# Input projection of a hybrid decoder layer: from a stage of its own into the attention stage, pair by pair

## The chip, the cores and the metric

The kernel runs on all 8 cores of one Trainium2 chip. Each core computes one of the eight sequences of the batch; the cores exchange nothing. The metric is the device time of the slowest core in microseconds (us).

## What is computed

One post-norm decoder layer. A single projection makes queries, keys and values for two mixers, whose outputs are joined, projected, normalised, and sent through a gated MLP with a causal depthwise convolution.

```
S, D, DFF = 4096, 1024, 2816
proj = h @ w_in                                   # (8, 4096, 2304)
qa, ka, va, qb, kb, vb = split(proj)              # 512,128,128,512,512,512 columns
oa = rms_norm(mixer_a(qa, ka, va, sinks), g_a)    # window 128, 8 heads on 2 key heads, ALiBi
ob = rms_norm(mixer_b(qb, kb, vb), g_b)           # 8 heads; dilations 1, 4, 16, merged by denominators
h  = layer_norm(ALPHA * h + concat(oa, ob) @ w_o)
u  = causal_dwconv(h @ w_up, conv_w, conv_b)
h  = layer_norm(ALPHA * h + (gelu(u[..., :DFF]) * u[..., DFF:]) @ w_down)
```

## The kernel before

The program is written out by hand: `Prog` keeps one list of operations for each engine, in the order in which the Python code emits them, and turns the reads and writes of each operation into semaphore waits. Each engine runs its list strictly in order. DMAs that convert f32 to bf16 are issued by POOL, plain ones by SP; each of the two queues keeps its order. `P.barrier()` makes every engine wait for all that came before.

There are three stages.

The first (lines 261 to 294) is the projection. POOL loads the whole of `w_in` (converted) and one tile of 512 tokens of x at a time into `xb`; behind each tile it also queues the conversion of one eighth of `w_up` and `w_down` into DRAM copies in bf16, and once that of `w_o`. For each tile PE runs 18 column chunks of 8 matmuls; ACT and DVE evict them in turn into `pj`, and SP writes `pj` to `projT_d` in DRAM.

The second (lines 296 to 454) is attention. It loops over 8 pairs of heads. Pairs 0 to 3 belong to mixer A and share one k and v; pairs 4 to 7 belong to mixer B and have three patterns each (r = 1, 4, 16, which is also the stride with which q, k and v are read). `issue_loads` fetches q, k, v of the next pair from `projT_d`. For each pattern PE transposes v in four groups through the one buffer `bt`, which DVE copies into `vaug` (line 362). Then come 32 blocks: `emit_scores(i)` (two score matmuls into one of two bank pairs, an exponential on ACT, and the mask with the ALiBi factor), and `emit_pv(i - 2)` (two or four output matmuls into one of three banks, which DVE copies or adds into `acc32`). The mask is put on in one of two ways: in 3 blocks of 5 two more matmuls put a bias into the bank first (`use_bias`, line 385), in the other 2 DVE multiplies the exponentials by a table. After the last pattern the pair is normalised (line 440) in 8 chunks of 1024 tokens: Ln and Exp on ACT, through two buffers each of `lnl` and `rec`, and a multiply on DVE into one of two `oT`, which SP stores to `accT_d`.

The third (from line 456) does the rest: output projection, norms, MLP. It reads `accT_d`, x and the converted weights.

PE's matmuls all go through the helper at line 198, ACT's through 207, DVE's and POOL's two-operand ones through 211, copies through 225, DMAs through 194; the transposes stand at line 367.

Of the kernel before, what the change touches and what calls it, by code (L numbers as in the profile page):

```python
# [164 lines left out]
def build_nc(upto="C", debug=False):  # L165
# [64 lines left out]
    with ExitStack() as es0:  # L230
# [30 lines left out]
        t_proj = [Tok() for _ in range(18)]  # L261
        with ExitStack() as esA:
            w_in_bf = sb(esA, "w_in_bf", [128, 8, 2304], BF16)
            xb = [sb(esA, f"xb{i}", [128, 8, TT], BF16) for i in range(2)]
            pj = [sb(esA, f"pj{i}", [128, 18, TT], BF16) for i in range(2)]
            t_win = [Tok() for _ in range(8)]
            t_xb = [Tok(), Tok()]
            t_pj = [Tok(), Tok()]
            dma("pool", xb[0][:], xT_v[:, :, 0:TT], "xb0", writes=[t_xb[0]])
            for kc in range(8):  # L270
                dma("pool", w_in_bf[:, kc, :], w_in_v[:, kc, :], f"win{kc}", writes=[t_win[kc]])
            dma("pool", xb[1][:], xT_v[:, :, TT:2 * TT], "xb1", writes=[t_xb[1]])
            for tti in range(NTT):
                b = tti % 2
                if 1 <= tti and tti + 1 < NTT:
                    nb_ = (tti + 1) % 2
                    dma("pool", xb[nb_][:], xT_v[:, :, (tti + 1) * TT:(tti + 2) * TT], f"xb{nb_}", writes=[t_xb[nb_]])
                dma("pool", wup_d[:, tti, :], w_up_v[:, tti, :], "wupc", writes=[t_wup[tti]])
                dma("pool", wdn_d[:, tti, :, :], w_down_v[:, :, tti * 128:(tti + 1) * 128], "wdnc", writes=[t_wdn])
                if tti == 0:  # L280
                    dma("pool", wo_d, w_o_v, "woc", writes=[t_wod])
                for c0 in range(0, 18, 2):
                    for kc in range(8):
                        for c in (c0, c0 + 1):
# [528 lines left out]
```

How the kernel before makes its waits and increments, by code:

```python
            def run(e, engine):  # L127
                waited = {}
                for o in self.ops[e]:
                    for d in o.deps:
                        s, v = d.signal
                        k = id(s)
                        if waited.get(k, 0) < v:
                            engine.wait_ge(s, v)
                            waited[k] = v
                    if o.fn is None:
                        continue
                    inst = o.fn(engine)
                    if o.is_dma:
                        inst.then_inc(o.signal[0], 16)
                    elif o.needed:
                        inst.then_inc(o.signal[0], 1)
```

## Time and profile before

| | |
|---|---|
| time, median of 2 runs | 2798.64 us (2746.97 and 2850.32) |
| time of the profiled execution | 2743.31 us |
| its span, slowest core | 2741.7 us (cores 2734.4 to 2741.7) |
| PE busy | 2009.1 us, 73% |
| DVE busy | 1436.7 us, 52% |
| ACT busy | 1234.6 us, 45% |
| POOL busy | 339.8 us, 12% |
| mean granted clock of TensorE | 0.836 |

The clock is given as a share of full speed (2.4 GHz); 0.50 is the lower of its two levels, 1.2 GHz, and numbers between come from a stretch with both. A busy PE is not PE at its peak. The busy shares are means over stages that differ, so they have to be read by stage.

### The profile page before, as it was taken

To read this page: it belongs to the slowest core of one execution; us is meant where nothing else is said; L and a number is where in the kernel's file an instruction comes from. 1 tells how busy PE (TensorE), PEld (TensorE's weight loads), DVE (VectorE), ACT (ScalarE), POOL (GpSimd) and SP (SyncE) were. 2 spreads that over 40 slices of the span, in tenths; PEclk is the share of its full clock that TensorE was granted. 3 is DMA by queue.
4 is the path that set the end of the run, shared out by engine and by line. 5 is a ranking of instruction groups with operands and counts; after the bars stand their busy time and mean duration, and the time that the engine had idled before them with its cause. 6 is when DMAs were issued, how large, how long until landed. Compare 5 with 4: busy or idle time off the path is not lost.

```text
span 2741.7 us, 35046 instructions; the slowest of 8 cores (2734.4 to 2741.7 us)
## 1 busy us (share of the span) xinstructions
PE 2009.1 (73%) x10099; PEld 897.1 (33%) x10224; DVE 1436.7 (52%) x3032; ACT 1234.6 (45%) x1892; POOL 339.8 (12%) x353
## 2 busy tenths in 40 slices
PE   4788925468686867477787786786787786786895
PEld 1333413234343433123233332332332332332332
DVE  0111115556565666265556655655755755755753
ACT  0111117664645465355445535535435535435443
POOL 1000010000000000012111211211211211211321
PEclk9999967677666676688898898998998998998998
DMA  9999960130101000422333432522522532432433
GB/s 136 152 144 139 146 160 32 49 106 1 63 1 62 1 16 1 156 85 85 121 109 94 150 99 83 160 88 83 170 93 69 170 94 83 158 106 68 153 104 118
DMA packets 182536, 267.68 MB, mean 98 GB/s; under 512 B 29264, under 2 KB 154320, under 8 KB 177872
## 3 DMA queue, kind: packets, MB, share of 16 engines
q1 hardware_dynamic: 132544, 165.81, 19.7%
q0 software_dynamic: 49808, 99.63, 18.8%
q8 instruction: 90, 1.47, 0.2%
q14 instruction: 94, 0.77, 0.1%
HBM read 258.06 MB, written 63.44 MB: 117 GB/s over the span
## 4 chain that ended last, share of the span: by engine, by line
PE 45%; ACT 20%; issue 14%; DVE 10%; DMA 9%; another core or an unknown queue 1%; POOL 1%; ACTq 0%; DVEq 0%; SPq 0%; POOLq 0%
PE pall L198 44%; DMA sb_xb<-xT 5%; ACT sb_yg L207 3%; ACT sb_sq L207 3%; ACT sb_yv L207 3%; DVE sb_tmpA L211 3%; ACT sb_rec L207 2%; ACT sb_at L207 2%; ACT sb_h L207 2%; DVE sb_yg L216 2%; PE bt L367 2%; ACT sb_lnl L207 2%; DVE sb_yv L216 2%; ACT sb_stA L207 1%; DMA sb_epair<-etab 1%
## 5 line engine op out<-in xcount | busy, mean ns | idle before, releaser
L198 PE MATMUL pall<-sb_h1b,sb_wu 128*128 128x512 bf16 x2764 | 692.7, 406 | 176.9 <-DVE sb_uh L225 149.6
L216 DVE SCALAR_TENSOR_TENSOR sb_yg<-pall,sb_cst,sb_yg 128x511 f32<-128x511 f32 x352 | 261.9, 744 | 472.2 <-ACT sb_yg L207 425.5
L198 PEld LDWEIGHTS pall<-sb_h1b,sb_wu 128*128 128x128 bf16 x2816 | 287.7, 103 | 568.3 <-issue 284.6
L207 ACT ACTIVATE sb_pt<-pall 128x512 bf16<-128x512 f32 (+1 forms) x512 | 279.9, 560 | 324.3 <-PE pall L198 319.4
L211 POOL TENSOR_TENSOR sb_gT<-sb_yg,sb_yv 128x512 bf16<-128x512 f32 x176 | 232.0, 1318 | 1269.8 <-ACT sb_yg L207 1017.4
L198 PE MATMUL pall<-sb_gT,sb_wd 128*128 128x512 bf16 x1379 | 332.5, 396 | 63.7 <-DVE sb_yg L216 27.2
L198 PE MATMUL pall<-sb_xb,sb_w_in_bf 128*128 128x512 bf16 x1129 | 263.3, 392 | 80.2 <-DMA sb_w_in_bf<-w_in 36.3
L207 ACT ACTIVATE sb_yg<-sb_yg 128x512 f32<-128x512 f32 x176 | 110.8, 630 | 419.1 <-DVE sb_yg L216 418.8
L216 DVE SCALAR_TENSOR_TENSOR sb_yv<-pall,sb_cst,sb_yv 128x511 f32<-128x511 f32 x352 | 260.3, 739 | 0.2 <-issue 0.2
L198 PE MATMUL pall<-sb_pt,sb_vaug 128*128 128x128 bf16 x1872 | 222.3, 246 | 3.9 <-DVE sb_pt L211 3.1
L198 PEld LDWEIGHTS pall<-sb_gT,sb_wd 128*128 128x128 bf16 x1408 | 141.4, 101 | 247.3 <-issue 99.5
L367 PE MATMUL bt<-sb_ident,sb_vT 128*128 128x128 bf16 x512 | 55.7, 274 | 210.8 <-DVE sb_vaug L225 179.1
L207 ACT ACTIVATE sb_yg<-pall,sb_cst 128x512 f32<-128x512 f32 x176 | 134.8, 766 | 162.9 <-PE pall L198 160.7
L225 DVE CAST sb_pj<-pall 128x512 bf16<-128x512 f32 x72 | 49.6, 691 | 292.5 <-PE pall L198 255.6
L198 PE MATMUL pall<-sb_qT,sb_kT 64*128 64x256 bf16 (+1 forms) x1024 | 194.2, 382 | 0.0
L198 PEld LDWEIGHTS pall<-sb_xb,sb_w_in_bf 128*128 128x128 bf16 x1152 | 114.4, 100 | 228.6 <-issue 102.9
L207 ACT ACTIVATE sb_pj<-pall 128x512 bf16<-128x512 f32 x72 | 42.8, 597 | 296.5 <-PE pall L198 259.0
L211 DVE TENSOR_TENSOR sb_acc<-pall,sb_acc 128x256 f32<-128x256 f32 x256 | 148.2, 610 | 39.9 <-PE pall L198 39.5
L207 ACT ACTIVATE sb_h<-sb_tmpA,sb_cst 128x512 f32<-128x512 f32 x128 | 100.2, 806 | 134.9 <-DVE sb_tmpA L211 134.9
L198 PE MATMUL pall<-sb_epair,sb_ident 128*128 128x256 bf16 (+1 forms) x608 | 137.5, 316 | 23.8 <-DMA sb_epair<-etab 13.8
L198 PEld LDWEIGHTS pall<-sb_pt,sb_vaug 128*128 128x128 bf16 x1872 | 120.4, 106 | 104.7 <-issue 77.7
L198 PE MATMUL pall<-sb_at,sb_wo_bf 128*128 128x512 bf16 x501 | 132.8, 391 | 22.4 <-DVE sb_at L216 20.6
(57 smaller groups left out, 1940.5 us busy)
## 6 DMA issues: line engine op xcount, KB each, us to landing
sb_wu<-wup_d SPq DMA_DIRECT2D x88, 1024.0 KB, 5.6
sb_wd<-wdn_d POOLq DMA_DIRECT2D x64, 704.0 KB, 4.5
projT_d<-sb_pj SPq DMA_DIRECT2D x8, 2304.0 KB, 37.7
sb_x<-xT SPq DMA_DIRECT2D x64, 256.0 KB, 7.1
yT<-sb_h POOLq DMA_DIRECT2D x64, 256.0 KB, 7.5
wup_d<-w_up POOLq DMA_DIRECT2D x8, 1408.0 KB, 54.5
sb_xb<-xT POOLq DMA_DIRECT2D x8, 1024.0 KB, 42.9
sb_qT<-projT_d SPq DMA_DIRECT2D x8, 1024.0 KB, 9.0
```

What stands on the lines that cost most here:

```text
L198: e.matmul(o, lhsT=l, rhs=r, start=s, stop=t), reads, writes)
L207: return e.activation(out=o, in_=i, func=fn, **kw)
L211: return P.op(eng, lambda e, o=out, a=in0, b=in1, p=op: e.tensor_tensor(out=o, in0=a, in1=b, op=p), reads, writes)
L216: e.scalar_tensor_tensor(out=o, in0=a, scalar=s, in1=b, op0=p0, op1=p1), reads, writes)
L225: return P.op(eng, lambda e, o=out, i=in_: e.tensor_copy(out=o, in_=i), reads, writes)
L367: a=vT[ki][:, st:st + r * 127 + 1:r]: e.transpose(o, a, ident[:]),
```

## The change

The first stage and `projT_d` go. x stays in the core as a whole (`xTb`, 8 tiles, converted), and so do three buffers `wq` for the columns of `w_in` that one pair needs; the host puts the columns into the order of the pairs. `proj_units(p)` makes the projection of pair p in units of 8 matmuls and one eviction, always on ACT, straight into `qT`, `kT`, `vT`. Pair 0 is projected ahead of the loop (24 units). During pair p the units of pair p + 1 are taken one by one from a list `pending`, after the scores of every `pend_every`-th block: 8 units on 32 blocks for pairs 1 to 3, 24 on 32 blocks for pair 4 (one after each of the first 24), and 24 on 96 for pairs 5 to 7. They use bank 6, so the output matmuls keep banks 4 and 5.

The conversions of `w_up`, `w_down` and `w_o` are queued one eighth at a pair. The slice of weights for pair p + 2 stands ahead of them, and waits until its buffer has been read.

To make room, the tables are halved and `use_bias` is off, so that DVE multiplies in every block; `vaug`, `lnl` and `oT` are single, `rec` is gone, and `oT` holds half a sequence. The normalisation runs in 16 chunks of 512, in two halves with a store each.

```
-            epair = sb(esB, "epair", [128, 32, 512], BF16)
+            epair = sb(esB, "epair", [128, 16, 512], BF16)
+            xTb = sb(esB, "xTb", [128, 8, S], BF16)
+            wq = [sb(esB, f"wq{i}", [128, 8, 384], BF16) for i in range(3)]
...
-            lnl = [sb(esB, f"lnl{i}", [128, 1024], F32) for i in range(2)]
-            rec = [sb(esB, f"rec{i}", [128, 1024], F32) for i in range(2)]
-            oT = [sb(esB, f"oT{i}", [128, S], BF16) for i in range(2)]
+            lnl = [sb(esB, f"lnl{i}", [128, 512], F32) for i in range(1)]
+            oT = [sb(esB, f"oT{i}", [128, S // 2], BF16) for i in range(1)]
...
+            issue_wq(0)
+            for tti in range(NTT):
+                dma("pool", xTb[:, :, tti * TT:(tti + 1) * TT], xT_v[:, :, tti * TT:(tti + 1) * TT], f"xb{tti}",
+                    writes=[t_xb[tti]])
+                if tti == 1:
+                    issue_wq(1)
+            for h4 in range(4):
                 dma("pool", epair[:, 4 * h4:4 * h4 + 4, :], etab_d[:, 4 * h4:4 * h4 + 4, :], "etab", writes=[t_ep])
...
+                def u(ci, tti):
+                    def f():
+                        bk = bank_list[pseq[0] % len(bank_list)]
+                        pseq[0] += 1
+                        dst, tdst = dests[ci]
+                        for kc in range(8):
+                            mm(banks[bk][:, :], wb[:, kc, ci * 128:(ci + 1) * 128], xTb[:, kc, tti * TT:(tti + 1) * TT],
+                               kc == 0, kc == 7, reads=[twb, t_xb[tti]], writes=[tbk[bk]])
+                        cp("act", dst[:, tti * TT:(tti + 1) * TT], banks[bk][:, :], reads=[tbk[bk]], writes=[tdst])
+                    return f
...
+            for u_ in proj_units(0, [2, 3, 4, 5, 6]):
+                u_()
...
+                pending = proj_units(p + 1, [6]) if p + 1 < 8 else []
+                if p + 2 < 8:
+                    issue_wq(p + 2)
+                dma("pool", wup_d[:, p, :], w_up_v[:, p, :], "wupc", writes=[t_wup[p]])
+                dma("pool", wdn_d[:, p, :, :], w_down_v[:, :, p * 128:(p + 1) * 128], "wdnc", writes=[t_wdn])
+                if p == 0:
+                    dma("pool", wo_d, w_o_v, "woc", writes=[t_wod])
+                nblk_total = 32 if p < 4 else 96
+                pend_every = max(1, nblk_total // len(pending)) if pending else 0
...
-                        use_bias = (bi % 5) in (0, 2, 4)
+                        use_bias = False
...
-                        obk = 4 + (oseq % 3)
+                        obk = 4 + (oseq % 2)
...
                             emit_scores(i)
+                            blk_count[0] += 1
+                            if pending and blk_count[0] % pend_every == 0:
+                                pending.pop(0)()
                         if i - LOOK >= 0 and DBG_LEVEL >= 3:
                             emit_pv(i - LOOK, pi == 0)
...
+                for half_t in range(2):
+                    for h in range(0 if not SKIP_NORM else 2, 2):
+                        for c8 in range(4):
...
+                            act(lnl[0][0:64, :], acc32[64:128, h, sl], AF.Ln,
+                                reads=toks + [t_es], writes=[t_lnl[0]], bias=bias)
+                            act(lnl[0][0:64, :], lnl[0][0:64, :], AF.Exp, reads=[t_lnl[0]],
+                                writes=[t_lnl[0]], scale=-1.0)
+                            tt_("dve", oT[oi][h * 64:(h + 1) * 64, osl], acc32[0:64, h, sl], lnl[0][0:64, :], ALU.mult,
+                                reads=toks + [t_lnl[0]], writes=[t_oT[oi]])
+                    dma("sp", accT_d[p][:, half_t * (S // 2):(half_t + 1) * (S // 2)], oT[oi][:], f"oT{oi}",
+                        reads=[t_oT[oi]], writes=[t_acc_d[p]])
```

The order of work on PE at the start of the first block loop, before. `sb_epair,sb_ident` is a bias pair, `sb_qT,sb_kT` scores, `sb_pt,sb_vaug` output matmuls:

```order
L198 MATMUL pall<-sb_xb,sb_w_in_bf 128x512 x1152
L367 MATMUL bt<-sb_ident,sb_vT 128x128 x32
L198 MATMUL pall<-sb_epair,sb_ident 128x256 x2
L198 MATMUL pall<-sb_qT,sb_kT 128x256 x4
L198 MATMUL pall<-sb_epair,sb_ident 128x256 x2
L198 MATMUL pall<-sb_qT,sb_kT 128x256 x2
L198 MATMUL pall<-sb_pt,sb_vaug 128x128 x2
L198 MATMUL pall<-sb_qT,sb_kT 128x256 x2
L198 MATMUL pall<-sb_pt,sb_vaug 128x128 x4
```

And the same place in the changed kernel, where `sb_xTb,sb_wq` is a projection unit:

```order
L196 MATMUL pall<-sb_xTb,sb_wq 128x512 x192
L372 MATMUL bt<-sb_ident,sb_vT 128x128 x32
L196 MATMUL pall<-sb_qT,sb_kT 128x256 x6
L196 MATMUL pall<-sb_pt,sb_vaug 128x128 x2
L196 MATMUL pall<-sb_qT,sb_kT 128x256 x2
L196 MATMUL pall<-sb_xTb,sb_wq 128x512 x8
L196 MATMUL pall<-sb_pt,sb_vaug 128x128 x4
L196 MATMUL pall<-sb_qT,sb_kT 128x256 x2
L196 MATMUL pall<-sb_pt,sb_vaug 128x128 x4
```

Of 1152 projection matmuls 192 stay ahead of the transposes; the others stand in eights between the scores of one block and the output of the block two before, and the bias pairs are gone.

POOL's queue up to the first conversions, before, ...

```order
L194 DMA sb_xb<-xT 128x8x512
L194 DMA sb_w_in_bf<-w_in 128x2304 x8
L194 DMA sb_xb<-xT 128x8x512
L194 DMA wup_d<-w_up 128x5632
L194 DMA wdn_d<-w_down 128x22x128
L194 DMA wo_d<-w_o 1024x1x1024
```

... and in the changed kernel:

```order
L192 DMA sb_wq<-w_in 128x8x384
L192 DMA sb_xTb<-xT 128x8x512 x2
L192 DMA sb_wq<-w_in 128x8x128
L192 DMA sb_xTb<-xT 128x8x512 x6
L192 DMA sb_epair<-etab 128x2048 x4
L226 MEMSET sb_vaug 128x64x64
L192 DMA sb_wq<-w_in 128x8x128
L192 DMA wup_d<-w_up 128x5632
L192 DMA wdn_d<-w_down 128x22x128
L192 DMA wo_d<-w_o 1024x1x1024
```

All of x and the tables now stand ahead of the first conversion.

## Rows read from the trace of the kernel before

**Rows 1.** Stretches, one per stage: length, busy time by engine, PEclk, DMA share, GB/s.
```profile
0.00:344.40 344.40, 263.30 (x1129) 114.36 (x1152) 49.97 (x76) 44.26 (x74) 28.08 (x39) 0.95 1.06 143
344.40:396.90 52.50, 5.02 (x38) 3.36 (x38) 2.77 (x4) 0.00 (x0) 11.25 (x10) 0.53 0.89 206
396.90:1103.50 706.60, 496.42 (x3980) 264.30 (x3978) 432.80 (x844) 417.84 (x640) 0.00 (x0) 0.70 0.09 32
```

**Rows 2.** The chain of work in order of time: start, length, what.
```profile
53.12 10.74 PE pall L198 x49
358.73 37.05 DMA sb_epair<-etab
```

**Rows 3.** DMA issues: count, size of each, median us from issue to landing.
```profile
projT_d<-sb_pj SPq DMA_DIRECT2D x8, 2304.0 KB, 37.7
sb_xb<-xT POOLq DMA_DIRECT2D x8, 1024.0 KB, 42.9
accT_d<-sb_oT SPq DMA_DIRECT2D x8, 1024.0 KB, 4.6
```

**Rows 4.** A stretch inside the first stage, columns as in rows 1.
```profile
50.00:74.00 24.00, 23.47 (x108) 10.45 (x107) 4.67 (x8) 4.13 (x7) 0.00 (x0) 1.00 1.06 104
```

**Rows 5.** Order of time, a block loop of mixer A: start, length, instruction, idle before.
```profile
418.19 0.28 PE L198 MATMUL pall<-sb_qT,sb_kT 64*128 64x256 bf16 x2
418.41 0.40 PE L198 MATMUL pall<-sb_pt,sb_vaug 128*128 128x128 bf16 x4
...
418.77 0.38 PE L198 MATMUL pall<-sb_epair,sb_ident 128*128 128x256 bf16 x2
...
419.28 0.42 DVE L211 TENSOR_TENSOR sb_pt<-sb_pt,sb_epair 128x512 bf16<-128x512 bf16 x1 [0.35 <-ACT sb_pt L207]
...
419.47 0.60 ACT L207 ACTIVATE sb_pt<-pall 128x512 bf16<-128x512 f32 x1 [0.29 <-PE pall L198]
...
419.62 0.75 DVE L225 COPY sb_acc<-pall 128x256 f32<-128x256 f32 x2
```

**Rows 6.** Order of time, normalisation of pair 0: its first chunk and last multiply.
```profile
421.13 1.15 ACT L207 ACTIVATE sb_lnl<-sb_acc,sb_es_sb 64x1024 f32<-64x1024 f32 x1
...
422.37 1.06 ACT L207 ACTIVATE sb_rec<-sb_lnl 64x1024 f32<-64x1024 f32 x1
...
423.53 1.22 DVE L211 TENSOR_TENSOR sb_oT<-sb_acc,sb_rec 64x1024 bf16<-64x1024 f32 x1 [1.02 <-ACT sb_rec L207]
...
440.08 1.22 DVE L211 TENSOR_TENSOR sb_oT<-sb_acc,sb_rec 64x1024 bf16<-64x1024 f32 x1 [1.16 <-ACT sb_rec L207]
```

**Rows 7.** Groups by shape, third stage: busy us, mean ns | idle before.
```profile
L207 ACT ACTIVATE sb_stA<-sb_stA 128x512 f32<-128x512 f32 x32 | 20.1, 629 | 3.2 <-ACT sb_stA L207 0.4
L207 ACT ACTIVATE sb_stA<-sb_stA,sb_epsl 128x512 f32<-128x512 f32 x16 | 11.5, 721 | 4.5 <-DVE sb_stA L216 4.3
L211 DVE TENSOR_TENSOR sb_tmpA<-sb_tmpA,sb_stA 128x512 f32<-128x512 f32 x128 | 86.4, 714 | 0.0
```

**Rows 8.** Block loops of pair 1, and strides 4 and 16 of pair 4.
```profile
448.00:471.00 23.00, 22.34 (x206) 11.86 (x204) 14.68 (x39) 17.07 (x30) 0.00 (x0) 0.88 0.01 2
634.00:659.00 25.00, 24.81 (x214) 12.66 (x213) 21.20 (x43) 16.98 (x31) 0.00 (x0) 0.92 0.01 2
667.00:701.00 34.00, 33.39 (x190) 15.46 (x188) 20.40 (x41) 15.54 (x32) 0.00 (x0) 0.50 0.00 1
```

**Rows 9.** Order of time, stride 4: scores, output, and accumulation.
```profile
642.88 0.40 PE L198 MATMUL pall<-sb_qT,sb_kT 64*128 64x256 bf16 x2
...
643.21 0.40 PE L198 MATMUL pall<-sb_pt,sb_vaug 128*128 128x128 bf16 x4
...
643.42 1.14 DVE L211 TENSOR_TENSOR sb_acc<-pall,sb_acc 128x256 f32<-128x256 f32 x2
```

**Rows 10.** Order of time, stride 16: scores of a first and of a last block.
```profile
683.56 0.66 PE L198 MATMUL pall<-sb_qT,sb_kT 64*128 64x256 bf16 x2
...
684.70 0.43 PE L198 MATMUL pall<-sb_qT,sb_kT 64*128 64x128 bf16 x2
```

More of the change, by code:

```diff
@@ L259, in build_nc @@
         mset("dve", epsl[:, 1:2], RMS_EPS, writes=[t_eps])
[L261 to L284, printed above, removed]
-                            bk = c % 4
-                            mm(banks[bk][:, :], w_in_bf[:, kc, c * 128:(c + 1) * 128], xb[b][:, kc, :],
-                               kc == 0, kc == 7, reads=[t_win[kc], t_xb[b]], writes=[tbk[bk]])
-                    for c in (c0, c0 + 1):
-                        bk = c % 4
-                        cp("act" if c % 2 == 0 else "dve", pj[b][:, c, :], banks[bk][:, :],
-                           reads=[tbk[bk]], writes=[t_pj[b]])
-                dma("sp", projT_v[:, :, tti * TT:(tti + 1) * TT], pj[b][:], f"pj{b}",
-                    reads=[t_pj[b]], writes=t_proj)
-        P.barrier()
         t_acc_d = [Tok() for _ in range(8)]
@@ L302, in build_nc @@
             vT = [sb(esB, f"vT{i}", [128, S], BF16) for i in range(2)]
[L303 removed]
+            vaug = [sb(esB, f"vaug{i}", [128, 32, 2, 128], BF16) for i in range(1)]
             acc32 = sb(esB, "acc32", [128, 2, S], F32)
@@ L341, in build_nc, with proj_units @@
-            issue_loads(PAIRS[0])
+            pseq = [0]
+            def proj_units(p, bank_list):
+                units = []
+                if p == 0 or p >= 4:
+                    ki = 0 if p < 4 else (p + 1) % 2
+                    dests = [(qT[p % 2], t_q[p % 2]), (kT[ki], t_k[ki]), (vT[ki], t_v[ki])]
+                else:
+                    dests = [(qT[p % 2], t_q[p % 2])]
+                wb = wq[p % 3]
+                twb = t_wq[p % 3]
+                def u(ci, tti):
[8 more added lines that the diff above has]
+                    return f
+                for tti in range(NTT):
+                    for ci in range(len(dests)):
+                        units.append(u(ci, tti))
+                return units
@@ L453, in build_nc @@
-                dma("sp", accT_d[p], oT[oi][:], f"oT{oi}", reads=[t_oT[oi]], writes=[t_acc_d[p]])
+                while pending:
+                    pending.pop(0)()
+                oi = 0
+                for half_t in range(2):
+                    for h in range(0 if not SKIP_NORM else 2, 2):
+                        head = (p + 4 * h) if p < 4 else 0
+                        for c8 in range(4):
+                            cc8 = half_t * 4 + c8
+                            sl = slice(cc8 * 512, (cc8 + 1) * 512)
+                            osl = slice(c8 * 512, (c8 + 1) * 512)
+                            toks = t_acc[cc8 * 4:(cc8 + 1) * 4]
+                            bias = es_sb[64:128, head:head + 1] if p < 4 else None
+                            act(lnl[0][0:64, :], acc32[64:128, h, sl], AF.Ln,
[6 more added lines that the diff above has]
+                        reads=[t_oT[oi]], writes=[t_acc_d[p]])
```

66 lines of the change are left out of this document (23 added, 43 removed).

## Prediction

> **What bounds the kernel now.** I read the stretches by stage first [rows 1]. From 0 to 344.4 us runs the projection: the DMA share is 1.06 at 143 GB/s, while PE is busy for 263 of 344 us at nearly full clock. The transfers bound it, not the matmuls. From 344.4 to 396.9 us PE works for 5 of 52.5 us: the kernel writes the last of `projT_d`, reads it back and fetches the tables; the chain of work shows the table transfer as its last piece [rows 2]. From 396.9 to 1103.5 us runs attention: the DMA share falls to 0.09, and PE, DVE and ACT are busy for 496, 433 and 418 of 707 us, so no engine is full and the stages follow one another. The remaining 1638 us (2741.7 less 1103.5) are code that the change leaves alone. The sum is made against the profiled execution: 2743.3 us for a span of 2741.7. That is 55 under the median of the two runs shown and 4 under the lower of them.
>
> Inside attention I then read instructions in order of time. In a block loop PE sets the pace: the scores hold it for 0.22 us until the output matmuls start, these for 0.36 until the bias pair, and that pair is 0.38 long [rows 5]. Then comes the normalisation of the pair, from the first Ln at 421.13 to the end of the last multiply at 441.30, 20.2 us, in which ACT and DVE alternate over two buffers and PE stands [rows 6]. Transposes (four groups, about 2 us each) precede every loop; they stay as they are.
>
> **Lead-in (gain).** The queue on POOL now carries, in this order, a weight slice of 0.79 MB (128x8x384 bf16), eight x tiles of 1024 KB [rows 3] with a second slice of 0.26 MB among them, and half the table, 2.10 MB: 11.53 MB until the first multiply, 9.44 until x is complete. At 143 GB/s [rows 1], from about 3 us on, x is there at 69 and the table at 84 us. A projection unit is 8 matmuls; 49 took 10.74 us [rows 2], so a unit is 1.75 us and the 24 units of pair 0 (42 us) lie behind the transfers but for the last three, 5.2 us. With the eviction (0.6) and four transpose groups (8) the loop begins at 84 to 86 instead of 396.9: **-311**. All the other conversions (w_up, w_down and w_o in bf16: 11.5 + 5.8 + 2.1 = 19.4 MB by their shapes) move under attention, where DMA had a share of 0.09. Bounds: at the 104 GB/s of [rows 4] the loop starts at 114 (-283); at the 206 GB/s of the gap [rows 1], with projection and transposes behind it, at 65 (-332).
>
> **Loops with one unit to four blocks** (pairs 0 to 2, and the three patterns of pairs 4 to 6). All blocks now take the DVE multiply, so the bias pairs go; a unit is put after every fourth scores, and its eviction is an extra ACT copy of 0.60. I walk one group from the end of a unit (0). ACT copies until about 0.75 (0.60, and some 0.15 for the hand-over), then does the exponential of the next block until 1.34; DVE multiplies from 1.42 (0.42) and can only then evict the previous output, which ends at 2.18 (0.42 and 0.33 for two in a row [rows 5]). There are now two output banks instead of three, so the second next output waits for that eviction: PE goes on at 2.2 with outputs (0.33), scores (0.22) and the next unit (1.75). Period 4.5 us, where PE's own work would be 4 x 0.57 + 1.75 = 4.0. Eight groups are 36 us, and 1.75 more for one unit at half clock after the idle normalisation: 37.5, against 24 now (23 [rows 8] and 1 of start-up). +13, six times: 78.
> With stride 4 the eviction adds into the accumulator at 0.57 instead of copying, and scores take 0.33 [rows 9]: the same walk gives 4.9, 41 us against 26: +15, three times: 45.
> With stride 16 scores take 0.66 and 0.43 [rows 10], less the 0.07 by which rows overlap. At full clock a group is 3.2 + 1.75 = 4.95, so 41 us; at half clock 3.7 + 3.5 = 7.2, so 58 us; now it is 35.5, at a granted clock of 0.50 throughout although PE counts 33.4 of 34 us busy [rows 8]. I take 42, because the unit is the very stream that ran at 1.00 in [rows 4]: +6.5, three times: 20. The other end is +22 each.
> Pair 3 must place 24 units into its first 24 blocks and has one bank for them. Each unit waits for the copy of the one before (0.17 + 0.60 + 0.05), so 2.57 a block: 62 us, 8 blocks at 0.87 and one slow unit, 70 against 24: +46.
> Pair 7 has no units. Its blocks are bound by the chain scores, exponential, multiply, eviction over two banks, 0.87 (stride 1), 1.0 (stride 4), and by DVE in stride 16: 28 + 32 + 30 against 24 + 26 + 35: +5.
> Loops: 78 + 45 + 20 + 46 + 5 = **+194**.
>
> **Normalisation.** 16 chunks of 512 replace 8 of 1024, and there is one buffer in place of two plus two: Ln, Exp and multiply now follow one another. A 512-column Ln is 0.72 with a bias operand, an Exp 0.63 [rows 7]; a DVE operation on two f32 operands of 512 is 0.71, where the multiply of 1024 now takes 1.22 [rows 6, 7]. Hand-overs are 0.09 and 0.10 [rows 6]. Together 2.2 us, and a little less where there is no bias operand; times 16 it is 35: +15 a pair, **+120**. PE, and behind it the next pair's transposes, wait for it whole, as they do now.
>
> **The half store.** The second half's first multiply waits until the first half's store has left the only `oT`. 1024 KB lands in 4.6 us [rows 3], so 512 KB lies between 2.3 and 4.6, less 1.4 for the Ln and Exp that run meanwhile: 2 us for pairs 4 to 7. In pairs 0 to 3 POOL's conversions for two pairs later are released by the last projection unit, hence just when the normalisation begins; at the rate of `projT_d` under such load (2304 KB in 37.7 [rows 3]) the store takes 8.4, a wait of 7. I take 4, since 2.95 MB are through in 20 us, about when the store starts. 4 x 2 + 4 x 4 = **+24** (8 to 40).
>
> **Sum.** -311 + 194 + 120 + 24 = +27, so **2770 us**.
>
> **Rivals.**
> Stride 16 stays at half clock (ends slower). Of the three loops shown the one at 0.50 is this one [rows 8]. Against it stand the dense units. It adds 3 x 16: 2818. It decides as soon as two of the three loops take 55 us or more.
> All loops with units stay at half clock: 54 us for 37 in twelve loops, and pair 3 at 24 x 4.3: about +245, 3015. The other two loops reached 0.88 and 0.92 with such gaps [rows 8], which speaks against it.
> The Trainium skill ("TensorE: Matmul & The Clock Gate", A second HAM failure mode: psum-queue depth-cycling) says that a PE which cycles through PSUM banks with short pauses may swing between both clocks; by it the time would be this rival's 3015, by the rows 2770; the 0.50 of the stride-16 loop agrees that a busy count alone doesn't hold the clock.
> The walk's waits don't come (faster): if the eviction is not late, a group costs PE's own 4.0, that is -4 in each of nine loops, and if no store is waited for another -24: 2710; with the lead at its lower bound 2689. DVE is free 0.7 us in each group, which speaks for some of it.
> The stores meet the conversions in full: 4 x 3 more, and a tail behind them in the next pair: 2785 to 2802.
> The x tiles come at 104 GB/s: 2798.
> Conversions starve: they are now issued while DVE runs bf16 multiplies. No stretch of the trace has both together. 19.4 MB have some 700 us before the last stage reads them, so it costs only below 28 GB/s, a fifth of [rows 1]; then the last stage starts late, by 100 us at 24 GB/s: 2870.
> The Trainium skill ("SBUF — State Buffer", SBUF: two separate sides) states that GpSimd can't write DMA descriptors while DVE holds the port they share; by that rule this rival would be the likely one, and no run here shows it so far.
>
> **Chances.** The sum as it stands 0.45; stride 16 at half clock 0.16; all at half clock 0.04; no waits 0.15; stores in full 0.10; slow x tiles 0.07; starved conversions 0.03. A measurement of this kernel can tell about 2% from no change, 2688 and 2798 here. Faster: a third of the no-wait case and the lead's lower bound, 0.07. Slower: both clock cases 0.20, starvation 0.03, half of the stores and a part of the slow tiles 0.07: 0.30. Within: 0.63. The range 2705 to 2850 leaves out the low end of the no-wait case (0.07), all loops at half clock, starvation, and two slow cases together (0.04): 0.18. The likeliest case alone would be 2740 to 2800.
>
> **What would show it.** First attention exponential at 84 to 90 us. Stretches of 36 to 39 us for loops of pairs 0 to 2, about 70 for pair 3, 41 for stride 4, and the granted clock above 0.8 in the stride-16 loops of pairs 4 to 6. 35 us from first Ln to last multiply, with one gap of 2 to 7 us in the middle that a store ends. The last stage 1638 us as before. I am wrong if the loops of pairs 4 to 6 take 55 us, if transposes begin to wait for `vT`, or if the x tiles finish past 90 us.

## The result, and the profile after

The changed kernel takes 2877.95 us, median of 13 runs; the kernel before took 2750.64 (median of 10) beside it. The ratio is 1.045, with a 95% interval of 1.043 to 1.048: slower by 4.5%, and outside the range of the prediction (2705 to 2850). The ratios leave out executions in which cores of a die showed a lower granted clock and a longer span than the others, and for a like reason (a lower clock on all eight cores) one kernel below, with no units in stride 16, is read from its second measurement.

The profiled execution took 2869.1 us (span 2867.6) against 2743.3 (2741.7), hence 126 more where 27 was forecast. By stage (length, busy time by engine, PEclk, DMA share, GB/s), to be read against [rows 1] (the first stretch now ends with the first attention exponential, the second with the last multiply of the normalisation):

```profile
0.00:101.68 101.68, 55.88 (x228) 23.24 (x228) 3.07 (x8) 15.82 (x26) 21.67 (x28) 0.90 1.07 135
101.68:1234.60 1132.92, 667.96 (x4332) 325.77 (x4332) 541.42 (x1213) 511.79 (x888) 14.74 (x16) 0.72 0.20 26
1234.60:2867.60 1633.00, 1249.64 (x5056) 513.79 (x5056) 953.04 (x2109) 772.58 (x1178) 299.55 (x304) 0.88 0.35 113
```

The projection stage is gone (101.7 in place of 396.9), the last stage is as before (1633 against 1638), and attention grew from 706.6 to 1132.9. Put on the prediction's terms (lengths between the first exponentials, first Lns and first `vaug` copies in order of time, before and after):

| term | before | after | change | forecast |
|---|---|---|---|---|
| first attention exponential at | 396.9 | 101.7 | -295 | -311 |
| loops, pairs 0 to 2 | 24.2, 24.3, 24.6 | 39.4, 38.7, 38.8 | +44 | +39 |
| loop, pair 3 | 24.2 | 72.2 | +48 | +46 |
| stride 1, pairs 4 to 6 | 25.7, 25.5, 25.2 | 39.7, 40.0, 39.9 | +43 | +39 |
| stride 4, pairs 4 to 6 | 27.3, 27.3, 28.0 | 43.7, 41.9, 41.9 | +45 | +45 |
| stride 16, pairs 4 to 6 | 35.5 each | 55.7, 54.3, 54.6 | +58 | +20 |
| pair 7, three loops | 89.4 | 92.0 | +3 | +5 |
| normalisation, pairs 0 to 3 | 20.2 each | 47.5, 46.3, 47.4, 59.0 | } +190 | } +144 |
| normalisation, pairs 4 to 7 | 19.5 | 36.9, 36.9, 36.9, 37.9 | | |
| transposes | | | -4 | 0 |
| last stage | 1638.2 | 1633.0 | -5 | 0 |

Three groups of rows carry the miss. The first are the last two x tiles on PE (start, length, instruction, idle before it):

```profile
75.48 5.34 PE L196 MATMUL pall<-sb_xTb,sb_wq 128*128 128x512 bf16 x24 [1.70 <-DMA sb_xTb<-xT]
86.14 7.80 PE L196 MATMUL pall<-sb_xTb,sb_wq 128*128 128x512 bf16 x24 [5.32 <-DMA sb_xTb<-xT]
```

The last x tile is there at 86 us, not at 69, and its three units take 7.8 us in place of 5.3. The second are pieces of the chain of work: the stores for which the second half of the normalisation waits, in pairs 0 and 3 and in pair 4, which has no conversion beside it:

```profile
159.68 11.57 DMA accT_d<-sb_oT
469.49 22.98 DMA accT_d<-sb_oT
684.20 2.59 DMA accT_d<-sb_oT
```

The third is a stretch of the stride-16 loop of pair 5 on PE, in order of time:

```profile
818.37 3.48 PE L196 MATMUL pall<-sb_xTb,sb_wq 128*128 128x512 bf16 x8
821.69 0.39 PE L196 MATMUL pall<-sb_pt,sb_vaug 128*128 128x128 bf16 x4
822.01 0.66 PE L196 MATMUL pall<-sb_qT,sb_kT 64*128 64x256 bf16 x2
...
825.12 3.52 PE L196 MATMUL pall<-sb_xTb,sb_wq 128*128 128x512 bf16 x8
```

and the same stretch cut at the units' edges (columns as in the first fence):

```profile
818.40:821.65 3.25, 3.25 (x10) 1.16 (x9) 1.01 (x3) 0.38 (x1) 0.00 (x0) 0.51 0.00 0
821.75:825.10 3.35, 2.99 (x21) 1.21 (x19) 2.25 (x6) 2.15 (x4) 0.00 (x0) 0.99 0.00 0
825.15:828.40 3.25, 3.25 (x10) 1.13 (x9) 1.00 (x3) 0.38 (x1) 0.00 (x0) 0.50 0.02 5
828.50:831.90 3.40, 3.03 (x21) 1.25 (x19) 2.23 (x6) 2.15 (x4) 0.00 (x0) 0.99 0.00 0
```

The granted clock swings in step with the group: half speed (1.2 GHz) exactly while the unit runs, the densest piece of all, and full speed (2.4 GHz) for the thin blocks behind it. A mean of 0.7 over the loop hides that the whole price falls on the unit, 3.5 us for 1.75.

### The profile page after: what moved, and what is told of

The parts are those of the page before. It is cut to its first block, busy times and chain, and to the rows that moved or that the text cites. A ratio compares the mean times of both kernels' runs of the same rounds, so it can differ in the third digit from the quotient of the medians.

```text
span 2867.6 us, 34638 instructions; the slowest of 8 cores (2841.6 to 2867.6 us)
## 1 busy us (share of the span) xinstructions
PE 1973.5 (69%) x9616; PEld 862.8 (30%) x9616; DVE 1497.5 (52%) x3328; ACT 1300.2 (45%) x2092; POOL 336.0 (12%) x348
## 4 chain that ended last, share of the span: by engine, by line
PE 42%; ACT 23%; issue 14%; DVE 13%; DMA 6%; POOL 1%; ACTq 0%; another core or an unknown queue 0%; DVEq 0%; SPq 0%; POOLq 0%
PE pall L196 40%; ACT sb_lnl L205 5%; DVE sb_oT L209 3%; ACT sb_yg L205 3%; ACT sb_yv L205 3%; ACT sb_sq L205 3%; DMA accT_d<-sb_oT 2%; ACT sb_at L205 2%; DVE sb_tmpA L209 2%; ACT sb_pt L205 2%; DVE sb_yg L214 2%; PE bt L372 2%; DVE sb_yv L214 2%; ACT sb_h L205 1%; DMA sb_wd<-wdn_d 1%
## 5 line engine op out<-in xcount | busy, mean ns | idle before, releaser
L196 PE MATMUL pall<-sb_h1b,sb_wu 128*128 128x512 bf16 x2816 | 700.9, 408 | 177.9 <-DVE sb_uh L223 160.5
L196 PE MATMUL pall<-sb_xTb,sb_wq 128*128 128x512 bf16 x1152 | 336.3, 448 | 51.6 <-DMA sb_xTb<-xT 41.9
L196 PE MATMUL pall<-sb_gT,sb_wd 128*128 128x512 bf16 x1408 | 328.6, 391 | 58.8 <-DMA sb_wd<-wdn_d 31.5
L209 DVE TENSOR_TENSOR sb_pt<-sb_pt,sb_epair 128x512 bf16<-128x512 bf16 (+1 forms) x512 | 204.0, 399 | 91.4 <-ACT sb_pt L205 85.3
L196 PE MATMUL pall<-sb_pt,sb_vaug 128*128 128x128 bf16 x1872 | 208.4, 237 | 60.8 <-DVE sb_acc L223 29.3
L209 DVE TENSOR_TENSOR sb_oT<-sb_acc,sb_lnl 64x512 bf16<-64x512 f32 x128 | 87.6, 684 | 252.6 <-ACT sb_lnl L205 183.0
L209 DVE TENSOR_TENSOR sb_acc<-pall,sb_acc 128x256 f32<-128x256 f32 x256 | 155.1, 608 | 101.1 <-PE pall L196 100.8
L196 PEld LDWEIGHTS pall<-sb_pt,sb_vaug 128*128 128x128 bf16 x1872 | 130.3, 104 | 186.7 <-issue 156.4
L196 PEld LDWEIGHTS pall<-sb_xTb,sb_wq 128*128 128x128 bf16 x1152 | 116.3, 110 | 219.8 <-issue 137.9
L223 DVE COPY sb_acc<-pall 128x256 f32<-128x256 f32 x256 | 106.7, 419 | 91.1 <-PE pall L196 90.7
L372 PEld LDWEIGHTS bt<-sb_ident,sb_vT 128*128 128x128 bf16 x512 | 44.3, 134 | 359.9 <-issue 359.9
## 6 DMA issues: line engine op xcount, KB each, us to landing
wup_d<-w_up POOLq DMA_DIRECT2D x8, 1408.0 KB, 39.9
```

Of the source, the lines that this page charges most:

```text
L196: e.matmul(o, lhsT=l, rhs=r, start=s, stop=t), reads, writes)
L209: return P.op(eng, lambda e, o=out, a=in0, b=in1, p=op: e.tensor_tensor(out=o, in0=a, in1=b, op=p), reads, writes)
L223: return P.op(eng, lambda e, o=out, i=in_: e.tensor_copy(out=o, in_=i), reads, writes)
L372: a=vT[ki][:, st:st + r * 127 + 1:r]: e.transpose(o, a, ident[:]),
```

## The experiments

Each makes one edit to the changed kernel; the last two kernels put several edits together. Times of single stages are those of the profiled execution's slowest core, as in the table above. "Attention ends" is the end of the last normalisation.

### Two buffers in the normalisation

```
-            wq = [sb(esB, f"wq{i}", [128, 8, 384], BF16) for i in range(3)]
+            wq = [sb(esB, f"wq{i}", [128, 8, 384], BF16) for i in range(2)]
...
-            lnl = [sb(esB, f"lnl{i}", [128, 512], F32) for i in range(1)]
-            oT = [sb(esB, f"oT{i}", [128, S // 2], BF16) for i in range(1)]
+            lnl = [sb(esB, f"lnl{i}", [128, 512], F32) for i in range(2)]
+            oT = [sb(esB, f"oT{i}", [128, S // 2], BF16) for i in range(2)]
...
+                    oi = half_t
...
+                            li = c8 % 2
```

> The changed kernel with two lnl and two oT (the room comes from two wq in place of three). Theory: the normalisation grew from 20 to 37 to 47 us a pair because one buffer makes Ln, Exp and multiply follow one another, and because the second half waits for the first half's store. Then first Ln to last multiply is what ACT needs, 16 x (0.72 + 0.63 + 0.1), about 24 us, with no gap that a store ends: about 20 us less in each of pairs 0 to 3 and 13 in each of pairs 4 to 7, in all 130 to 150, so about 2735 for a profiled execution of 2869. Rival: ACT or DVE is slowed by something other than the shared buffer (the conversions under way, a slower pair of operations at 512 columns), and the chunk stays above 2 us: 2800 to 2830.

Measured: 2711.8 us, 0.980 of before (0.971 to 0.990). That is 23 less than the 2735 expected. The normalisation takes 24.2 us four times and 22.8 four times, 188 in all in place of 349. Rows of ACT in pair 0, in order of time:

```profile
134.68 0.72 ACT L205 ACTIVATE sb_lnl<-sb_acc,sb_es_sb 64x512 f32<-64x512 f32 x1
135.49 0.63 ACT L205 ACTIVATE sb_lnl<-sb_lnl 64x512 f32<-64x512 f32 x1
136.14 0.72 ACT L205 ACTIVATE sb_lnl<-sb_acc,sb_es_sb 64x512 f32<-64x512 f32 x1
```

ACT runs without a pause, 1.46 a chunk, and the conversions run beside it (DMA share 1.03 from 131 to 154 us) without slowing it. So the single buffers alone, of `lnl` and `oT` together, turn the kernel from 2% faster than before to 4.5% slower. The loops hardly moved (690 in all against 693). The exponential starts at 92.2: with two `wq`, the third slice waits in POOL's queue for pair 0's units, and so do the conversions behind it. The last stage took 15 us longer than in the changed kernel (1648); it varied from 1633 to 1650 among these kernels (1703 in one execution without units in stride 16), and the cause stays open.

### Conversions under the loop

```
-                dma("pool", wup_d[:, p, :], w_up_v[:, p, :], "wupc", writes=[t_wup[p]])
-                dma("pool", wdn_d[:, p, :, :], w_down_v[:, :, p * 128:(p + 1) * 128], "wdnc", writes=[t_wdn])
-                if p == 0:
-                    dma("pool", wo_d, w_o_v, "woc", writes=[t_wod])
...
+                    if pi == 0:
+                        gate = [t_va[0][0].writers[-1]]
...
+                            P.op("pool", lambda e, o=o, i=i: e.dma_start(out=o, in_=i), (), writes, gate, lane)
+                        cdma(wup_d[:, p, :], w_up_v[:, p, :], "wupc", [t_wup[p]])
+                        cdma(wdn_d[:, p, :, :], w_down_v[:, :, p * 128:(p + 1) * 128], "wdnc", [t_wdn])
+                        if p == 0:
+                            cdma(wo_d, w_o_v, "woc", [t_wod])
```

> The changed kernel with the conversions of w_up, w_down and w_o gated on the last copy of the first pattern's transposes, so that they run under the block loop and not in the normalisation. Theory: the stores of pairs 0 to 3 wait 10, 9, 10 and 22 us because these conversions fill the DMA engines at that moment; then these waits fall to 2 or 3 us, as pairs 4 to 7 show without conversions beside them, in all 40 to 45 us less, about 2826. Rival 1: the store is slow for a reason of its own (its rows, the first use of DRAM pages) and the waits stay at 9 to 22: 2869. Rival 2: conversions and DVE's multiplies hold each other up; then the loops of pairs 0 to 3 grow by more than 10 us each, or the conversions come too late and the last stage starts late: over 2869.

These lines stand behind the transposes of each pair's first pattern. The gate is the first of the four copies into `vaug`, not the last, so the conversions start some 5 us ahead of the loop. Measured: 2823.0 us, where 2826 was expected. The normalisations of pairs 0 to 3 fall from 47.5, 46.3, 47.4, 59.0 to 39.1, 38.2, 38.3, 38.9. The chain of work of pair 0, and the loop of pair 0 under which the conversions now run (columns as above):

```profile
150.44 3.18 DMA accT_d<-sb_oT
```
```profile
100.00:120.00 20.00, 16.84 (x140) 9.06 (x140) 13.16 (x37) 12.30 (x23) 0.00 (x0) 1.00 1.05 106
```

A store of the same size lands in 3.2 us when no conversion runs beside it, and in 11.6 and 23.0 when one does: that is the cause of the long waits. The second rival falls as well: 106 GB/s flow in a stretch in which DVE, multiplying and copying in turn, is busy for 13 of 20 us, and the loop is 38.9 us, against 39.4.

### No units in the stride-16 loop

```
-                            if pending and blk_count[0] % pend_every == 0:
+                            if pending and (blk_count[0] % pend_every == 0 if p < 4 else blk_count[0] % 8 in (3, 5, 0)):
```

> The changed kernel with the 24 units of pairs 5, 6 and 7 placed in the first 64 blocks (three to eight blocks) and none in the stride-16 loop. Theory: a unit in the stride-16 loop costs 3 us since PE runs there at half clock, and that loop is at half clock by itself: without units it takes 31 us (pair 7) in place of 55, and the stride 1 and 4 loops grow by four units at about 1.6 to 1.9 us: 46 and 49 in place of 40 and 42; 10 us less a pair, 30 in all, about 2839. Rival: units keep the clock up wherever they stand and the price moves with them: stride 1 and 4 grow to 50 to 55 each, no change in the sum: 2860 to 2880.

> The kernel without units in the stride-16 loops once more, timed in rounds. In its one look the attention stage ended at 1183 us in place of 1235, and yet the span was 2886, since the last stage took 1703 us at a granted clock of 0.76 to 0.79 on all eight cores. If that was a passing state of the chip, the fast runs come at about 2835 to 2845 with a last stage of 1635 to 1645; if the edit itself brings the lower clock, all of them stay at 2870 to 2890.

Measured: 2887 in the first execution; then 2820.7, the median of four (1.024 of before, 1.016 to 1.033), 18 less than the 2839 expected, with a last stage of 1647 in place of 1703. So the long last stage was not the edit's doing. The edit takes 58 us off the nine loops of pairs 4 to 6, against the slowest core of the changed kernel, and 35 against its other cores, which had fewer slow stride-16 loops: stride 16 falls to 31.3, 31.0, 31.3, and the stride-1 and stride-4 loops, with 12 units in place of 8, grow only to 41.9 and 44.4 (pair 4). I had expected 46 and 49. Four more units cost some 2 us there, half a microsecond each, where a unit in stride 16 costs 3 on that slowest core (24 us for eight). Stretches of the stride-1 and the stride-16 loop of pair 4:

```profile
512.00:550.00 38.00, 37.29 (x263) 18.62 (x263) 21.30 (x58) 22.43 (x42) 0.00 (x0) 0.94 0.04 8
610.00:640.00 30.00, 28.37 (x152) 11.71 (x152) 25.13 (x62) 15.32 (x32) 0.00 (x0) 0.50 0.01 2
```

Without units the stride-16 loop runs at half clock throughout, as in [rows 8], and still takes only 31 us; DVE is busy for 25 of 30 us in it.

### Stride-16 scores read at consecutive tokens

```
+                        sa, sr = (st, r) if r < 16 else (bi * 128, 1)
...
-                               kT[ki][h * 64:(h + 1) * 64, st:st + r * 127 + 1:r],
-                               qT[qi][h * 64:(h + 1) * 64, st:st + r * (nq - 1) + 1:r],
+                               kT[ki][h * 64:(h + 1) * 64, sa:sa + sr * 127 + 1:sr],
+                               qT[qi][h * 64:(h + 1) * 64, sa:sa + sr * (nq - 1) + 1:sr],
```

> The changed kernel whose stride-16 scores read q and k at consecutive tokens: other scores than the reference's, all sizes, counts and waits the same. Theory A: the reads at stride 16 (scores pairs of 0.66 and 0.43 us against 0.22 to 0.28) stretch PE's work and keep the granted clock low; then the stride-16 loops of pairs 4 to 6 take 40 to 44 us at a granted clock above 0.8, pair 7's about 26, 45 us less in all, about 2824. Theory B: the low clock comes from the form of the loop (half of its blocks have 128 queries, 3 matmuls a block instead of 6) and the reads are only counted longer: the clock stays near 0.5 to 0.7 and the loops at 48 to 55: 2845 to 2869.

Measured: 2827.5 us, where theory A said about 2824. The stride-16 loops of pairs 4 to 6 take 40.0, 39.3 and 39.6; pair 7's, without units, 28.8. Pair 4's stretch, pair 7's, and a unit with the blocks behind it:

```profile
610.00:650.00 40.00, 30.93 (x224) 15.81 (x228) 26.09 (x65) 19.01 (x41) 0.00 (x0) 0.92 0.00 1
1116.00:1145.00 29.00, 23.52 (x160) 10.92 (x158) 26.21 (x64) 15.38 (x32) 0.00 (x0) 0.50 0.01 2
```
```profile
627.82 1.90 PE L196 MATMUL pall<-sb_xTb,sb_wq 128*128 128x512 bf16 x8
...
629.88 0.28 PE L196 MATMUL pall<-sb_qT,sb_kT 64*128 64x256 bf16 x2
```

Theory A: with the strided reads gone, everything else equal, the units run at full clock, although PE is busy for a smaller share (31 of 40 us in place of 49 of 52). The other cores agree. Pairs 4 to 6 on eight cores are 24 stride-16 loops an execution: with flat reads they all took 39.3 to 41.3 us, at 0.89 to 0.94. With strided reads and units, four executions (the changed kernel, two buffers, conversions under the loop, first transfers in order) have 96, of which 54 took 54 to 56 us and the others 43 to 51. The evidence is less than these counts say, since the loops of one execution go together (with two buffers all 24 were slow), and the flat kernel ran once. Strided scores alone are not the whole of it: pair 7 stays at 0.50 with flat reads too, and the loop before had no unit and 0.50.

### The first transfers in the order of their use

```
             issue_wq(0)
+            dma("pool", epair[:, 0:1, :], etab_d[:, 0:1, :], "etab0", writes=[t_ep0])
...
+            x_last = [t_xb[NTT - 1].writers[-1]]
+            for e0, e1 in ((1, 4), (4, 10), (10, 16)):
+                P.op("pool", lambda e, a=e0, b=e1: e.dma_start(out=epair[:, a:b, :], in_=etab_d[:, a:b, :]),
+                     (), [t_ep], x_last, "etab")
```

> The changed kernel with another order of the first transfers: the slice of the table that pair 0 needs (128 KB) ahead of x, and the rest of the table and all conversions only once the last x tile has landed. Theory: the x tiles were late (86 us, not 69) because DMAs that stand behind them in the queue share the engines with them from the moment they are issued; the engines moved 12 MB by 86 us, 140 GB/s, of which x and weights were 9.4. Then x lands by 70 to 74 and the first exponential starts at 84 to 89 in place of 96 to 103: about 14 us less, 2855. Rival: the x tiles are limited by their own form (2 KB rows that are converted, 110 GB/s whatever else runs), and the exponential starts at 96 to 102 as before.

The conversions stand behind these in POOL's queue. Measured: 2852.5 us. That this is near the 2855 expected is in part luck: the lead-in is 13 us shorter on the profiled cores, but the loops are 22 shorter too, and the normalisations are 7 and the last stage 12 longer. The first exponential starts at 84.9 to 92.6 us on the eight cores (middle 88.4), in place of 96.4 to 102.8 (middle 97.9). In four other executions whose first transfers were as in the changed kernel the middle lay between 95.6 and 99.2. On the profiled core the rest of the table is issued as soon as the last x tile has landed, at 75.8 us, and PE is now what ends last: three tiles' units follow one another without a pause.

```profile
65.34 15.70 PE L196 MATMUL pall<-sb_xTb,sb_wq 128*128 128x512 bf16 x72 [1.99 <-DMA sb_xTb<-xT]
```
```profile
75.78 1.63 POOL L309 DMA_DIRECT2D sb_epair<-etab  x3 [60.72 <-DMA sb_xTb<-xT]
```

So sharing with later transfers (table and conversions together) cost 7 to 11 us. The rest of the gap to the forecast of 84 to 86 is that x is complete at 75.8 and not at 69: with little else in the queue the rate fell to 90 GB/s from 60 to 75 us, at a DMA share of 0.59, and the cause of that stays open. The same run shows the stride-16 loops at 54.4, 43.3 and 48.1 us, with the same code as in the changed kernel. Pair 5, in the 43.3:

```profile
796.00:834.00 38.00, 35.16 (x201) 15.01 (x200) 23.60 (x58) 17.85 (x35) 0.00 (x0) 0.98 0.00 1
```
```profile
806.71 1.90 PE L196 MATMUL pall<-sb_xTb,sb_wq 128*128 128x512 bf16 x8
...
808.77 0.66 PE L196 MATMUL pall<-sb_qT,sb_kT 64*128 64x256 bf16 x2
```

This loop can hold the full clock, with a group of 5.2 us, or swing, and which it does is not set by the program alone.

### Units in the normalisation

```
-                            if pending and blk_count[0] % pend_every == 0:
-                                pending.pop(0)()
...
+                            chunk_no += 1
+                            while n_un - len(pending) < n_un * chunk_no // 16:
+                                pending.pop(0)()
```

> The changed kernel with the projection units taken out of the block loops and put between the chunks of the normalisation, where PE stands (buffers unchanged, single). Theory: in the loops a unit is on the path (an extra 1.2 us each in pairs 0 to 2, 2 in pair 3, 1.4 in stride 1 and 4, 3 in stride 16), in the normalisation it is hidden but for its ACT copy. Loops fall to pair 7's 29 to 31 us in every pair (in all about 30 + 42 + 3 x 46 = 210 less), the normalisation grows by 0.6 a unit: 5 in pairs 0 to 2, 14 in pairs 3 to 6 (about 70 more, less what the store waits hide): about 2730. Rival: PE runs at half clock in the normalisation too (3.5 us a unit, 84 us for 24), which gives back 45 us in each of four pairs: about 2840 to 2870.

The last lines stand between the Exp and the multiply of a chunk; units use banks 2, 3 and 6 there. Measured: 2642.8 us, where 2730 was expected. The loops fall from 693 us in all to 473, and the normalisations together do not grow (340 against 349). That sum hides two changes. In pairs 4 to 6 a normalisation with 24 units takes 44.2 to 45.4 in place of 36.9, 0.3 us a unit. In pairs 0 to 3 it takes 43.3, 38.8, 40.0 and 47.0 in place of 47.5, 46.3, 47.4 and 59.0, because the conversions have moved as well: the weight slice ahead of them waits for the last projection unit, and that now stands at the end of a normalisation (POOL issues at 155, 227, 300 and 389 us) and not at its start. So most stores no longer meet them; pair 1's:

```profile
217.74 2.62 DMA accT_d<-sb_oT
```

Against the run with the conversions under the loop (39.1, 38.2, 38.3, 38.9) the units cost 4, 1, 2 and 8 us in pairs 0 to 3. A normalisation of 24 units, pair 4's:

```profile
505.00:540.00 35.00, 34.84 (x161) 15.90 (x163) 8.89 (x13) 27.16 (x47) 0.00 (x0) 1.00 0.04 16
```

The rival falls: the units are dense there, and the clock is full. PE is busy for all of it. The 120 units of pairs 1 to 7 had cost 220 us in the loops, 1.8 each; where PE had been idle they cost about 0.3, with single buffers, by which a chunk takes 2.2 us there even without them.

### All edits together

Two buffers, conversions under the loop, units in the normalisation, first transfers in order; then, in the second kernel, also the third output bank, which no unit needs during the loops any more.

```
-                        obk = 4 + (oseq % 2)
+                        obk = 4 + (oseq % 3)
```

> All edits together: two lnl and two oT, conversions under the loop, units between the chunks of the normalisation, the first transfers in the order of their use. Loops 29 to 32 us each (16 of them, 3 for strides 4 and 16 of half the pairs), normalisation 26 to 30 in pairs 0 to 2 and about 42 in pairs 3 to 6 (24 units of 1.75), 23 in pair 7, transposes 6, first exponential at 86: attention ends at about 940 and the kernel takes about 2580 to 2600, 0.94 of before. Rival: the units run at half clock in the normalisation (84 us in pairs 3 to 6): about 2750.

> All edits together, and the output matmuls get their third bank back, since bank 6 holds no unit during the loops any more. Theory: a loop without units is paced by scores, exponential, multiply and eviction over two output banks (0.87 to 1.0 a block), so a third bank takes 2 to 4 us off each of the 16 loops: 2540 to 2570 where the version with two banks took 2597 to 2599. Rival: PE itself paces these loops, since it runs at half clock in them (granted 0.50, busy 97%, four output matmuls in 0.61 us): the third bank changes nothing, 2590 to 2600.

Measured: 2598.7 us, 0.944 of before (0.936 to 0.951), and with the third bank 2553.5, 0.928 (0.927 to 0.930), both as expected. In the first of the two the normalisations with 24 units take 44.3 to 46.3 us and those with 8 units 28.9 to 29.9, where two buffers without units took 22.8 and 24.2. So with two buffers a unit costs 0.6 to 0.95 us there, about half of its price in the loops or less. The third bank takes stride 1 of pairs 4 to 6 from 29.5 to between 24.0 and 28.2, stride 4 from 31.5 to 28.5, stride 16 from 31.2 to 30.0: two banks did pace these loops, as the prediction's walk for pair 7 had it, at least in part. The rival holds for what is left: in stride 4 of pair 4 PE now counts busy for all of the time at half clock, and so does DVE. That stretch, and the stages of the last kernel, columns as above:

```profile
379.00:405.00 26.00, 25.89 (x180) 13.66 (x179) 25.70 (x61) 16.58 (x30) 0.00 (x0) 0.50 0.01 2
```
```profile
0.00:88.54 88.54, 51.18 (x228) 21.92 (x228) 3.08 (x8) 15.82 (x27) 19.01 (x25) 0.95 0.98 133
88.54:901.83 813.29, 693.24 (x4332) 343.83 (x4332) 530.64 (x1213) 513.49 (x888) 17.59 (x19) 0.70 0.29 39
901.83:2550.80 1648.97, 1259.74 (x5056) 516.26 (x5056) 953.53 (x2108) 773.05 (x1178) 300.00 (x304) 0.88 0.35 112
```

The fused kernel is 7% faster than the kernel before once the projection lies where PE had been idle and the other edits are in; how much of them the kernel before could have used by itself was not run. The same matmuls as in the changed kernel now end attention at 902 us in place of 1235.

## Why the prediction was wrong

It forecast +27 and got +126. Four terms failed: stride 16 by 38, the half store by 34, the lead-in by 16 and the chunk of the normalisation by 12. In the lead-in and in stride 16 a premise was wrong and not only a size. The other loops came as the walk had them, 9 off together, and transposes and last stage gave -9.

**Lead-in, -311 forecast, -295 measured.** The failed step is "9.44 until x is complete": it lets nothing that stands behind x in the queue move before x is there. The rate was right. The stretches of the changed kernel give it:

```profile
3.00:20.00 17.00, 0.00 (x0) 0.00 (x0) 0.00 (x0) 1.49 (x2) 17.00 (x19) 1.00 1.01 121
20.00:40.00 20.00, 13.31 (x48) 5.16 (x48) 0.00 (x0) 3.53 (x6) 0.21 (x1) 1.00 1.14 141
40.00:60.00 20.00, 14.00 (x52) 5.74 (x53) 0.00 (x0) 3.63 (x7) 0.00 (x0) 0.83 1.15 149
60.00:75.00 15.00, 11.63 (x46) 4.56 (x44) 0.00 (x0) 3.58 (x6) 0.00 (x0) 0.89 1.12 162
75.00:86.00 11.00, 5.34 (x24) 2.28 (x24) 0.00 (x0) 1.79 (x3) 0.00 (x0) 0.92 1.09 143
```

Length times GB/s, added up, is 11.9 MB by 86 us: 143 GB/s, the very figure taken from [rows 1]. But only 9.4 MB of it were x and weights. All these transfers were issued by 20 us, and table and conversions, later in the queue, moved along with the x tiles. The order of this queue was an order of issue, not of completion: held back until x had landed, they left x complete at 75.8 us in place of 86. The rival "x tiles at 104 GB/s" (-283) came near in time for another reason.

**Loops with units.** The walk held: a period of 4.5 was forecast, and 4.62 stands in the rows of stride 1 (one period of pair 4, PE in order of time):

```profile
537.29 0.38 PE L196 MATMUL pall<-sb_pt,sb_vaug 128*128 128x128 bf16 x4 [0.58 <-DVE sb_acc L223]
...
537.82 1.90 PE L196 MATMUL pall<-sb_xTb,sb_wq 128*128 128x512 bf16 x8
...
541.91 0.38 PE L196 MATMUL pall<-sb_pt,sb_vaug 128*128 128x128 bf16 x4 [0.58 <-DVE sb_acc L223]
```

The wait for the late eviction is there as described. Stride 4 (41 forecast, 41.9 to 43.7) and pair 3 (70 forecast, 72.2) came as the walk had them, too. Stretches of the stride-1 and the stride-4 loop of pair 4:

```profile
520.00:550.00 30.00, 26.47 (x209) 13.81 (x208) 18.07 (x49) 17.67 (x32) 0.00 (x0) 0.98 0.01 2
563.00:600.00 37.00, 32.70 (x216) 15.40 (x214) 24.15 (x56) 19.87 (x35) 0.00 (x0) 0.92 0.00 1
```

**Stride 16, +20 forecast, +58 measured.** The failed step is "I take 42, because the unit is the very stream that ran at 1.00 in [rows 4]". The stream that ran at 1.00 behind other units ran at 0.51 behind strided scores. In the profiled core the unit took 3.5 us, and a group 6.8, in all three loops (55.7, 54.3 and 54.6). So the rival "stride 16 stays at half clock", at 0.16, came true in size, though its own mark of two loops at 55 was just missed, and not in its course: it had the thin blocks at half clock too (7.2 a group), and only the unit was. The other cores of that execution were mixed; pair 5 on core 3 and on core 4:

```profile
800.00:840.00 40.00, 31.55 (x194) 14.00 (x192) 23.61 (x56) 19.78 (x38) 0.00 (x0) 0.96 0.01 1
```
```profile
800.00:840.00 40.00, 36.62 (x167) 14.41 (x166) 19.54 (x47) 14.56 (x29) 0.00 (x0) 0.71 0.00 1
```

On core 3 this loop took 43.1 us, close to the 42 forecast. Of the 24 loops of that execution 9 took 54 to 56 us and 15 took 43 to 48. Core 4 is the only core with three slow ones, and it is the slowest: its span is 2867.6, and the dies' medians are 2846.7 and 2848.5. On the other cores the term came out at +35 to +40 in place of +58. So some 20 us of the miss are the price of a metric that takes the slowest of eight cores, which the forecast of one core left out. What puts the loop at the edge is, by the flat reads, the strided scores: 0.66 and 0.43 us at either clock, against 0.28 and 0.23 for flat ones at full clock. Why one execution or core swings and another holds stays open.

The Trainium skill ("TensorE: Matmul & The Clock Gate", A second HAM failure mode: psum-queue depth-cycling) says that a PE which cycles through PSUM banks with short pauses between groups of matmuls can swing between both clocks. The traces agree in the stride-16 loops (0.51 and 0.99 in turn), and not in the other loops with units (0.98 and 0.92 above), for which the prediction had priced it at 3015.

**Normalisation, +120 forecast, +132 measured.** A chunk is 2.32 in pairs 0 to 3 and 2.23 in pairs 4 to 7. The sum had the three durations and two hand-overs; the third, back from DVE to ACT, is what a single buffer adds, and it was left out: 0.10, sixteen times, eight times, is the 12. In order of time, pair 3:

```profile
457.14 0.68 DVE L209 TENSOR_TENSOR sb_oT<-sb_acc,sb_lnl 64x512 bf16<-64x512 f32 x1 [1.63 <-ACT sb_lnl L205]
```
```profile
457.92 0.72 ACT L205 ACTIVATE sb_lnl<-sb_acc,sb_es_sb 64x512 f32<-64x512 f32 x1 [0.88 <-DVE sb_oT L209]
458.72 0.63 ACT L205 ACTIVATE sb_lnl<-sb_lnl 64x512 f32<-64x512 f32 x1
```

**The half store, +24 forecast, about +58 measured.** Pairs 4 to 7 came as said (1 to 2 each beyond the chunks). In pairs 0 to 3 the place was right and the size was not: 10, 9, 10 and 22. "I take 4, since 2.95 MB are through in 20 us" took the middle of the two ends, where the far one (8.4, from [rows 3]) was already too low. And pair 3 was taken to be like the others. POOL's issues before its normalisation, in order of time, show why it is not:

```profile
445.02 0.89 POOL L192 DMA_DIRECT2D sb_wq<-w_in  x1 [117.67 <-PE pall L196]
445.90 0.54 POOL L192 DMA_DIRECT2D wup_d<-w_up  x1
446.43 1.34 POOL L192 DMA_DIRECT2D wdn_d<-w_down  x1
447.76 0.53 POOL L192 DMA_DIRECT2D wup_d<-w_up  x1
448.29 1.35 POOL L192 DMA_DIRECT2D wdn_d<-w_down  x1
449.63 0.54 POOL L192 DMA_DIRECT2D wup_d<-w_up  x1
450.15 1.35 POOL L192 DMA_DIRECT2D wdn_d<-w_down  x1
```

The last slice of weights is the last wait in POOL's queue. With it the conversions of pairs 5, 6 and 7 go all at once, and the store stands 23 us among them. The rival "the stores meet the conversions in full" was therefore right, at a little more than its price (34 us over the forecast, not 15 to 32).

**The rivals that did not come.** Conversions did not starve: 106 GB/s in a loop with DVE's multiplies, above. There POOL had issued them before the first multiply. The rows of POOL just above are the better case: at 445 to 451 us the last blocks of pair 3 run, with a multiply on DVE at 445.54, 446.22, 446.89 and so on, and the issues take 0.54 and 1.35 us, as they did with no multiply beside them (0.55 and 1.37 at 95.5 us). The Trainium skill ("SBUF — State Buffer", SBUF: two separate sides) says that GpSimd can't write descriptors while DVE runs an operation in a two-port mode; for an operation with two SBUF inputs, as these multiplies are, it names only GpSimd operations that read SBUF. By these words it did not make the rival the likely one, as the prediction had it, and no run here shows such a stop. "The walk's waits don't come" fell too, by the rows of stride 1.

## What to carry to other kernels

Look for the stage in which an engine is idle before choosing where to put its extra work: the units cost 1.8 us each in the block loops, and 0.3 (single buffers) to 0.95 (two buffers) in the normalisation, where PE had been idle. When buffers are given up to make room, price each chain that they had kept apart, every hand-over and every wait for a store: here that came to 190 us, more than the 126 by which the whole change was slower. And a transfer that was queued behind another took its share of the engines all the same, so what must be there first may have to be issued alone.

## What the runs showed of the hardware

- The granted clock swung within a group of 6.8 us, at half for just the dense 3.3 us and at full for the thin 3.4. At a mean of 0.7 the group took 6.8 us, where it took 5.2 at full clock and was estimated at 7.2 for half clock throughout.
- The stride-16 loop without units ran at 0.50 with PE busy for 95% of it; loops with units ran at 0.92 and 0.98 (strides 4 and 1) with PE busy for 88%. The counted busy share did not tell which level was granted.
- Score matmuls with a stride of 16 took 0.66 and 0.43 us at either clock, while a unit of 8 took 1.90 or 3.5. With flat reads the same scores took 0.28 and 0.23 at full clock, and 24 of 24 loops kept it (0.89 to 0.94).
- A store of 512 KB landed in 2.6 to 3.8 us with no conversion beside it, and in 10.6 to 23.0 beside converting transfers on the other queue.
